# Hybrid decoder step on eight cores: one projection stage, and one stage for all that follows decode attention

**Trace summary.** The page is one execution under the profiler, slowest core; times in us unless marked ns, Lnnn a source line. Parts: engine busy times, 40 slices in busy tenths (PEclk is TensorE's granted clock), DMA queues, the critical chain, the costliest instruction groups (busy, mean ns, idle before and its releaser), DMA issues. The chain is left out here.

```text
span 2668.1 us, 29948 instructions; the slowest of 8 cores (2611.6 to 2668.1 us)
## 1 busy us (share of the span) xinstructions
PE 1726.7 (65%) x10429; PEld 797.5 (30%) x10562; DVE 1086.1 (41%) x1889; ACT 869.2 (33%) x1375; POOL 251.1 (9%) x222
## 2 busy tenths in 40 slices
PE   2589989989985599656667776464312138921295
PEld 1244444444443255311112222123312113410142
DVE  1134234334334010068899998602566300025014
ACT  1133233243232001168888994242100001111003
POOL 2000100100101000001000000001023210330000
PEclk9788787787787799858899999896555568955698
DMA  9611111122110644300000000004200295131833
GB/s 167 104 47 62 52 68 56 45 68 68 48 55 37 134 64 64 42 1 1 1 1 1 1 1 1 0 0 82 49 3 8 65 154 88 32 95 40 220 64 142
DMA packets 90572, 148.73 MB, mean 56 GB/s; under 512 B 17065, under 2 KB 75825, under 8 KB 82618
## 3 DMA queue, kind: packets, MB, share of 16 engines
q0 software_dynamic: 64464, 60.54, 15.8%
q1 hardware_dynamic: 25962, 86.27, 9.6%
HBM read 183.96 MB, written 23.35 MB: 78 GB/s over the span
## 5 line engine op out<-in xcount | busy, mean ns | idle before, releaser
L1093 DVE TENSOR_SCALAR_CACHE_REDUCE mbias<-acc,sm 128x512 bf16<-128x512 f32 (+7 forms) x144 | 376.2, 2613 | 17.9 <-DVE sm L1095 0.7
L976 ACT ACTIVATE Rb<-pq 128x1024 bf16<-128x1024 f32 x288 | 287.4, 1043 | 21.1 <-PE pq L919 15.4
L397 PE MATMUL pq<-W_mv,hT 128*128 128x512 bf16 x1023 | 265.2, 419 | 27.0 <-DMA W_mv<-w_in 26.8
L989 ACT ACTIVATE PT<-pq 128x512 bf16<-128x512 f32 x288 | 175.3, 609 | 173.6 <-PE pq L930 170.5
L751 PE MATMUL pq<-hT2a,Wba 128*128 128x512 bf16 (+1 forms) x1152 | 194.0, 332 | 39.3 <-DMA Wba<-w_in 39.3
L929 PE MATMUL pq<-QT,KTI 128*128 128x512 bf16 x254 | 101.5, 399 | 149.6 <-ACT PT L989 92.6
L760 PE MATMUL pq<-Wbb,hT2b 128*128 128x512 bf16 (+1 forms) x642 | 148.3, 392 | 72.9 <-DMA Wbb<-w_in 72.1
L560 DVE CAST Vaug<-pq 128x512 bf16<-128x512 f32 x64 | 44.3, 693 | 328.6 <-PE pq L397 328.6
L397 PEld LDWEIGHTS pq<-W_mv,hT 128*128 128x128 bf16 x1024 | 108.0, 106 | 170.2 <-issue 125.8
L414 PE MATMUL pq<-W_kv,hT 128*128 128x512 bf16 x481 | 127.1, 423 | 20.0 <-DMA W_kv<-w_in 17.6
L751 PEld LDWEIGHTS pq<-hT2a,Wba 128*128 128x128 bf16 x1152 | 98.1, 99 | 135.2 <-issue 48.1
(11 more groups left out here) (370 smaller groups left out, 2336.5 us busy)
## 6 DMA issues: line engine op xcount, KB each, us to landing
xt<-xk SPq DMA_DIRECT2D x32, 1024.0 KB, 5.9
Wbb<-w_in POOLq DMA_DIRECT2D x16, 1024.0 KB, 15.4
Wba<-w_in POOLq DMA_DIRECT2D x14, 1024.0 KB, 14.9
ypre<-xk SPq DMA_DIRECT2D x8, 1024.0 KB, 18.9
Wbo<-w_out POOLq DMA_DIRECT2D x8, 1024.0 KB, 24.0
y_out<-ypre SPq DMA_DIRECT2D x8, 1024.0 KB
h_scr<-hT SPq DMA_DIRECT2D x9, 512.0 KB, 2.7
hT2a<-h_scr SPq DMA_DIRECT2D x9, 512.0 KB, 12.9
```

What stands on the lines that cost most here:

```text
L397: ins = e.matmul(PB[4][:], lhsT=hT[:, T % 2, c, :], rhs=W_mv[:, c, q * 512:(q + 1) * 512], start=(c == 0), stop=(c == NCH - 1))
L976: relu_w.then_inc(e.activation(Rb[:, (U // 4) % 2, p % 4, :], PQ[U % 2][:], AF.Relu))
L989: eb_w.then_inc(e.activation(PT[:, F % 4, :], PB[5][:, 0:512], AF.Exp, scale=SC_ATT))
L1093: step(e.tensor_scalar(mbias[ab][:, 0:NK], A, sm[:, 3:4], 0.0, op0=ALU.is_ge, op1=ALU.add, accum_out=sm[:, 4:5]))
```

**Timings so far.**

| what | us |
|---|---|
| median of 3 runs (lowest, highest) | 2674.51 (2674.34, 2688.99) |
| the profiled execution | 2669.79 |
| its span, slowest core (cores 0 and 2) | 2668.1 |
| spans of the 8 cores | 2611.6 to 2668.1 |
| TensorE matmul busy | 1726.7 (65%) |
| VectorE busy | 1086.1 (41%) |
| ScalarE busy | 869.2 (33%) |
| POOL busy | 251.1 (9%) |

**Reference program.**

```python
h = rmsnorm(x, norm_w);  p = split(h @ w_in)          # q k v, q_idx k_idx w_idx, z_att | q k v i f, o, z_ml
scores = sum_h relu(q_idx . k_idx) * w_idx            # indexer; causal for the prompt
att = softmax(q . k over the 256 best scores) . v
h_ml = mlstm(q, k, v, i, f)                            # decode: one step on a state C (256x128 a head), n, m
a  = att * silu(z_att)
mo = headnorm(h_ml) * ml_norm_w * sigmoid(o) * silu(z_ml)
y  = rmsnorm(x + concat(a, mo) @ w_out, final_norm_w)  # w_out is 2048 x 2048
```

**Patch.** It moves work between stages and joins stages:

- planB's nine entries become the tail of planA. `MOZ`, `MQS`, `MKS`, `MVS`, `GS` stay in SBUF from there on; the gate product moves along on POOL. Stage 5, with its second read of the tokens, is gone.
- Prompt attention runs its tiles in the order `TI = (0, 2, 4, 6, 7, 5, 3, 1)`: chunks 1, 3, 5, 7, 8, 6, 4, 2 instead of 1 to 8. Position i in all loops now means tile TI[i]. The rule of `merged` is the same.
- At the start of decode attention, ahead of all else on POOL, the first two column groups of w_out are loaded into `WoA` (keys and values of the prompt are freed for it). The other two, `WoB`, are loaded at the start of the last stage. All of w_out then stays.
- Stages 6 to 9 become one block. The output is made tile by tile: `JOBS` takes column groups 0 and 1 of tiles 0 to 2, then groups 2 and 3 of these, then all four groups of tiles 3 to 8. Each tile is mixed shortly ahead (both multiplies on POOL, one buffer `mixml`, three for the transposed rows), normed and stored as soon as its four groups are added; `ypre` has three tiles instead of nine. Decode mLSTM and prompt states are spread between the jobs.

```diff
+                    planA += [("tok8", C_MQ, 512, "MQS", 0, None), ("tok8", C_MK, 512, "MKS", 0, None),
+                             ("tok8", C_MV, 512, "MVS", 0, None), ("tok8", C_MV + 512, 512, "MVS", 512, None), ("tok8", C_MI, 8, "GS", 0, None),
+                             ("tok", C_MO, 512, "MOZ", 0, AF.Sigmoid), ("tok", C_MO + 512, 512, "MOZ", 512, AF.Sigmoid),
+                             ("tok", C_MZ, 512, "ztmp", 0, AF.Silu), ("tok", C_MZ + 512, 512, "ztmp", 512, AF.Silu)]
...
-                    NKB = [4 * i + 4 for i in range(NOWN)]
+                    TI = (0, 2, 4, 6, 7, 5, 3, 1)
+                    NKB = [4 * t + 4 for t in TI]
...
 # decode attention, POOL
+                            for g in range(2):
+                                for hh2 in range(2):
+                                    cs = slice(hh2 * 8, hh2 * 8 + 8)
+                                    wo_in[0].then_inc(e.dma_start(out=WoA[:, g, cs, :], in_=w_out_v[:, cs, g * 512:(g + 1) * 512]), 16)
                             new_z.then_inc(e.memset(kg[:, 2, :], 0.0))
...
 # the joined stage
+        JOBS = ([(t, g) for t in range(3) for g in (0, 1)] + [(t, g) for t in range(3) for g in (2, 3)] +
+                [(t, g) for t in range(3, NT2) for g in range(4)])
...
 # SP
+                st_in.then_inc(e.dma_start(out=NS[:], in_=st_n), 16)      # and MS, BI4, BF4
+                mln_in.then_inc(e.dma_start(out=mlnw_bc[:], in_=mlnorm_w.partition_broadcast(128)), 16)
+                for t in range(2):
+                    hm_in[t].then_inc(e.dma_start(out=hml[:, t, :], in_=hml_scr[t]), 16)
+                for t in range(3):
+                    y_in[t].then_inc(e.dma_start(out=ypre[:, t, :], in_=xrows2(t)), 16)
+                st_in.then_inc(e.dma_start(out=CS[:], in_=st_C.rearrange("s h (a p) d -> p (s h a) d", p=128)), 16)
+                f_in.then_inc(e.dma_start(out=fnw_bc[:], in_=fnorm_w.partition_broadcast(128)), 16)
+                for t in range(2, 5):
+                    w.wait_ge(mix_w, t - 1)
+                    hm_in[t % 2].then_inc(e.dma_start(out=hml[:, t % 2, :], in_=hml_scr[t]), 16)
...
+                for t in range(NT2):
+                    if t + 5 < NOWN:
+                        w.wait_ge(mix_w, t + 4)
+                        hm_in[(t + 5) % 2].then_inc(e.dma_start(out=hml[:, (t + 5) % 2, :], in_=hml_scr[t + 5]), 16)
+                    w.wait_ge(yn_w, t + 1)
+                    dst = y_out[t * 128:(t + 1) * 128, :] if t < NOWN else ys_out
+                    y_o[t % 3].then_inc(e.dma_start(out=dst, in_=ypre[:, t % 3, :]), 16)
+                    if 1 <= t and t + 2 < NT2:
+                        w.wait_ge(y_o[(t + 2) % 3], 16 * ((t + 2) // 3))
+                        y_in[(t + 2) % 3].then_inc(e.dma_start(out=ypre[:, (t + 2) % 3, :], in_=xrows2(t + 2)), 16)
...
 # TensorE
+                turn(0)
+                small_rows()
+                for n, (t, g) in enumerate(JOBS):
+                    if g == 0:
+                        if t + 1 < NOWN:
+                            turn(t + 1)
+                        if t < NOWN:
+                            w.wait_ge(mlt_w, t + 1)
+                        else:
+                            w.wait_ge(mls_w, 1)
+                    w.wait_ge(wo_in[g // 2], 64)
+                    w.wait_ge(yp_w, n - 3)
+                    for fc in range(16):
...
+                    o_mm2.then_inc(ins)
+                    if n == 3:
+                        rows_out(0, 4)
+                    elif n == 5:
+                        rows_out(4, 8)
+                    elif n == 7:
+                        factors()
+                    elif (t, g) == (6, 1):
+                        norms()
+                    elif g == 3 and 4 <= t < NOWN:
+                        state(t - 4)
...
 # ScalarE
+                turned(0)
+                small_rows()
+                gates()
+                turned(1)
+                rows_out(0, 4)
+                turned(2)
+                rows_out(4, 8)
+                w.wait_ge(rr_mm, 1)
+                scb_w.then_inc(e.copy(SCB[:].rearrange("p k m -> p (k m)"), PB[7][:, 128:208]))
+                for t in range(NT2):
+                    squares(t)
+                    if 4 <= t < NOWN:
+                        state(t - 4)
+                    if 3 <= t + 2 < NOWN:
+                        turned(t + 2)
...
 # VectorE
+                gates()
+                for n, (t, g) in enumerate(JOBS):
+                    add(n)
+                    if n == 1:
+                        factors()
+                        normaliser()
+                    elif n == 3:
+                        products(0)
+                        products(1)
+                    elif n == 6:
+                        products(2)
+                        products(3)
+                        rows()
+                    elif (t, g) == (2, 3):
+                        for u in range(3):
+                            norm(u)
+                    elif t >= 3 and g == 3:
+                        norm(t)
+                    elif 3 <= t < 7 and g == 1:
+                        states(t - 3)
```

More of the change, by code:

```diff
@@ L829, in evacA, with gate_product, after @@
                         return copy(out, tview(pb[:, 0:n]))
+                    def gate_product(e, w, ev_a):
+                        def after(g, table):
+                            if planA[g][3] != "ztmp":
+                                return
+                            off = planA[g][4]
+                            for pg, job, on_act, cnt in table:
+                                if pg == g:
+                                    t = job[1]
+                                    w.wait_ge(ev_a, cnt)
+                                    z_w.then_inc(e.tensor_tensor(MOZ[:, t, off:off + 512], MOZ[:, t, off:off + 512],
+                                                                 ztmp[:, (NT2 * (off // 512) + t) % 2, :], op=ALU.mult))
+                        return after
                     def store_new_rows(e, w, table, ev_a, ev_d):
@@ new lines, in build_program @@
+        WoB = sb("WoB", [128, 2, NCH, 512], BF16, st, "right")
+        MLR = sb("MLR", [128, 3, 8, 128], BF16)
+        MLS = sb("MLS", [128, 8, 128], BF16)
+        mlnw_bc = sb("mlnw_bc", [128, 1024], F32)
+        mixml = sb("mixml", [128, 1024], BF16)
+        hml = sb("hml", [128, 2, 1024], F32)
+        ypre = sb("ypre", [128, 3, D], F32)
+        fnw_bc = sb("fnw_bc", [128, D], F32)
+        junk3 = sb("junk3", [128, 512], BF16)
+        sq3 = sb("sq3", [128, NT2, 8], F32)
+        CS = sb("CS", [128, 32, 128], F32)
@@ new lines, in build_program @@
+        NS = sb("NS", [4, 512], F32)
+        MS = sb("MS", [4, 4], F32)
+        BI4 = sb("BI4", [4, 4], F32)
+        BF4 = sb("BF4", [4, 4], F32)
+        sc = sb("sc", [4, 16, 4], F32)
+        SC = sb("SC", [4, 5, 4], F32)
+        Rr = sb("Rr", [4, 5, 4, 4], F32)
+        SCB = sb("SCB", [128, 5, 16], F32)
+        prod = sb("prod", [4, 512], F32)
+        Sel = sb("Sel", [4, 4, 128], BF16)
+        QB = sb("QB", [128, 4, 512], BF16)
+        KB = sb("KB", [128, 4, 512], BF16)
+        CQ = sb("CQ", [128, 32], F32)
@@ new lines, in build_program @@
+        ctmp = sb("ctmp", [128, 8, 128], F32)
+        VT = sb("VT", [128, 8, 4], F32)
+        MZT = sb("MZT", [128, 8, 4], F32)
+        mlnwT = sb("mlnwT", [128, 8], F32)
+        HS = sb("HS", [128, 4, 4, 2], F32)
+        H2 = sb("H2", [128, 4, 4, 2], F32)
+        DV = sb("DV", [128, 4, 4, 2], F32)
+        tot = sb("tot", [128, 16], F32)
+        NSn = sb("NSn", [4, 512], F32)
+        Cn = sb("Cn", [128, 2, 2, 128], F32)
+        nrow = sb("nrow", [1, 4, 128], F32)
+        mrow = sb("mrow", [4, 1], F32)
@@ new lines, in build_program @@
+        st_in, sd, g1_w, e1_w, g2_w, e2_w = (sig(n) for n in ("st_in", "sd", "g1_w", "e1_w", "g2_w", "e2_w"))
+        ms_w, ns_w, rr_w, cs_w, m_o, d_o = (sig(n) for n in ("ms_w", "ns_w", "rr_w", "cs_w", "s_out", "w_mq"))
+        rr_mm, scb_w, sel_w, qk_mm, qb_w, vt_mm, vt_w, wn_mm, wn_w = (
+            sig(n) for n in ("rr_mm", "scb_w", "sel_w", "qk_mm", "qb_w", "vt_mm", "vt_w", "wn_mm", "wn_w"))
+        h2_w, hn_mm, tot_w, rt_w, mls_w = (sig(n) for n in ("h2_w", "hn_mm", "tot_w", "rt_w", "hTd"))
@@ new lines, in build_program @@
+        hm_in, hm_w, mix_w, mx_mm, mlt_w = [sig("x_in0"), sig("hml_o")], sig("hm_w"), sig("mix_w"), sig("mx_mm"), sig("mlt_w")
+        mln_in, mls_z = sig("nw_in"), sig("cst_dve")
+        ct_mm, cn_w2, mr_w, st_out = sig("c_mm"), sig("cst_w"), sig("hTa"), [sig("w_kig"), sig("w_kv")]
+        f_in, y_in = sig("gc_in"), [sig("out_kv0"), sig("out_ki0"), sig("h_in")]
+        y_o = [sig("h_out"), sig("scr_o"), sig("i128_in")]
+        o_mm2, yp_w, sq_w, ss_w, rc_w, yn_w = (sig(n) for n in ("pj_mm", "ev_d", "sq_act", "sqa_w", "rms_dve", "hbf_w"))
```

620 lines of the change are left out of this document (261 added, 359 removed).

**Effect.** Faster: a run takes 5.2% less time than it did.

The changed kernel takes 2547.3 us (median of 4 runs, 2522.9 to 2604.9) against 2677.5 for the kernel before, ratio 0.948 [0.940, 0.955]. That is 38 us above the predicted 2509.5, inside its range. The profiled execution took 2543.5 us, its span 2541.9: 126 us less than before, where the sum of the prediction had 165.

The account below looks back on a forecast made before the run. VectorE's threshold searches bound prompt attention; decode attention is one chain, later stages mostly wait. Projection -20, attention -34, early load +12, joined stage -123 make -165: 2505 profiled, 2509.5 us as median, range 2465 to 2565.

Parts of the forecast that it names:

- Projection: Merged projection: the second stage's 223.4 us go, the nine added entries cost 203.6; gain 20 us.
- Attention: Prompt attention in the new tile order: 634.9 us instead of 670.0; gain 34 us.
- The pair's price of 0.46 us: Prompt attention: time each score pair adds when run between key blocks beside a search, 0.46 us.
- Rival 2: Prompt attention: the new order gives nothing, score pairs cost full price among many keys, +47 us, total 2556; chance 0.10.
- Early load: Start of decode attention: half of w_out loaded ahead of the index-key gathers delays them; loss 12 us.
- Joined stage: Stages 6 to 9 as one block: 203 us instead of 326.3; gain 123 us.
- First wait: Joined stage's start: third output job waits for the third tile's mLSTM row, mix and transposes until 44 us.
- Jobs: Joined stage: 34 output jobs of 16 matmuls at 3.49 us each, 118.5 us.
- Small steps: Joined stage, TensorE between jobs: transposes, broadcast rows, factors, prompt states and the fourth tile's wait, 31 us.
- Rival 1: Joined stage starts sooner and hides its small steps: 173 us instead of 203, total 2479; chance 0.15.
- Rival 3: Joined stage at half clock: 34 jobs at 1.2 GHz cost another 118 us, total 2628; chance 0.08.
- Rival 4: Joined stage: three x buffers act as one, 46 us a tile, total 2770; chance 0.02.

Follow-up runs that it names:

- all four edits: Changed kernel with index-key gathers ahead of the WoA loads, decode states issued late, small steps rearranged and dense projection entries first: 2409.5 us, ratio 0.9239.
- two edits worth 15 us each: Changed kernel with decode states and final norm's weights issued last (joined stage 215.8 us), or with state matmuls and ScalarE's copies rearranged (215.7 us).

**Why the prediction was right or wrong.**

**Projection, 20 forecast, 14 measured** (8 to 23 alone): mechanism right, two terms mis-sized. The prediction gave the added entries one wait of 15.6 us and then the 58.7 us run of small entries as before. The first wait came out at 17.75 (2.2 more), and the run at 63.3 (4.6 more); the rest came 1 us shorter. The run holds four waits for weights, and three of them are longer than before. Neither bound, the wait gone or a second one like it, came about. What the prediction did not see at all is that the order of the entries decides: it took over the 58.7 us with the wait of 17.2 in them. 33 us lay in the order, more than the merging gained.

**Attention, 34 and 30**: the mechanism held, and only the end was short by 5 us. Up to the end of the search of 8 chunks 365.3 (365.4), step with search 6 108.7 (109.7), step with search 4 80.7 (78.7), the rest 86 (81). The pair's price of 0.46 us, the one free choice, was right: free pairs would have made the step with search 6 95.0 us, pairs at full price 127. The old order put back and the new order alone both show the same gain. Rival 2 is out.

**Early load, 12 and 20**: the mechanism (gathers queued behind loads, a chain without cover) held and the price was short. The loads took the forecast 20 us (21.2), but the sum let the gather follow in 9. It took 22.8 from issue to read, and was issued 4.8 us later than before, because a table that VectorE waits for first landed after 10.7 us, against 5.4 with the gathers first. The forecast read was near 30 us, the measured one at 37.0, and 19.4 of the 19.7 us that decode attention lost are its distance from 17.6.

**Joined stage, 203 forecast, 228 measured**: the mechanism held in the main, and three of four terms were too small.
- First wait, 44 forecast, 53 measured: the step said "third row near 38" from the bandwidth of the bytes queued before it. But the row isn't queued with them, it is issued once SP is free, and SP was held 29.67 us by an issue. The step took an issue to cost nothing; the 5.31 us behind `CS` in the kernel before, which its rows did not take in, spoke against that. Moving the states off and freeing the gates took 19.5 us away. Freeing the gates alone left the third job at 52.4 us, where the kernels that leave the stage as it is have it at 52.7 to 56.2. The prediction had put the gates at 37 and the row's chain at 44, and the sum rightly went by the row. Both came late: the states landed 41 us in, and the row was issued at 36.
- Jobs, 118.5 forecast, 128.1 measured. The prediction took all 34 at the pace of the old stage, which ran at 0.99 of full clock. Here the granted clock was 0.92 over the stretch, since it fell behind the longer waits. This term had no price for the clock.
- Tail, 9.5 forecast, 9.3 measured: held.
- Small steps, 31 forecast, 38 measured (165.9 from the third job to the last matmul, less 128.1): 28.7 of waits and 9 of small matmuls. The four prompt states were priced 13 with all; their waits alone are 17.8, since ScalarE reaches them only behind the tile's squares. For the fourth tile 5 were set on its x row's load: VectorE does wait 5.5 us for it, but that hardly reaches TensorE. What TensorE lost there is 7.5 us to ScalarE's copy of the transposed rows. The x row stands right behind: with that copy moved, it costs TensorE 6.1 us, and 7.4 with all four edits.
- Rival 1 is out: the small steps were not hidden. Its 173 is not reached by all edits together either (208.8).

**Clock and buffers.** Rival 3 is out as a whole: the granted clock was 0.95, 0.83, 0.89 and 0.93 in the four stretches of the jobs, so 2.4 GHz for most of it. A small part of it came true: behind the start and four of the five longer waits the first output matmuls ran at 1.2 GHz, and that makes up 8 of the 9.6 us by which the jobs were under-priced. "0.95 or more" held in one of the four stretches. The Trainium skill ("TensorE: Matmul & The Clock Gate", Part 1) has activity release a throttled default; the trace agrees, with half clock right behind those waits and full clock after the first matmuls. Rival 4 is out: 19 us a tile for the last six ((2532 - 2418)/6), not 46.

**Landing of the states.** By the row of ten MB it was 31 us, measured 41 (2355.6 less 2314.5). The rule of the Trainium skill ("DMA: Bandwidth & Descriptors", Queues, rings and completion order), read as equal bytes for both queues, gave 50: the measured landing lies midway, so neither held as it was read.

**What to carry to other kernels.**

When stages are merged, price the queues and not only the bytes: a load put ahead of small, urgent transfers delays them (20 us here, more than the 17 it saved later), and a row behind a slow issue is late by that issue. Look up in the old trace how long the issue behind each transfer took (here 5.31 us behind `CS`). Order the entries so that the long compute runs while the weights of the short ones are fetched; here that was worth 33 us, twice the merging. And count each small step of a dense stage by what it waits for in the other engine's order, since one wait removed uncovers the next (two edits worth 15 us each gave 26). Count the clock too: most of the waits here also slowed the matmuls behind them, by 1 to 2 us each time.

**What was not expected of the hardware.**

- One issue on SP's queue took 29.67 us (29.01 in the kernel with the gates freed, 13.13 where it stands last), against 0.85 for the issue of `CS` ahead of it. The same load took 0.45 us to issue behind 9 MB of x tiles. `CS` goes in 4096 pieces of 512 bytes by its shape, which the trace of the kernel before counts as some 1030 packets of about 2 KB; that the number of pieces is what holds the issue behind it was not tried.
- Loads on POOL's queue also slowed a table of 64 KB on SP's: 10.7 us to landing against 5.4.
- The stretch up to the first projection's old entries takes 1124 us on one chip and mostly 1060 to 1065 on three others (1081 and 1089 in two profiled executions), with the same code; the kernel before is 58 us shorter there as well. The granted clock differs: from 200 to 400 us and from 400 to 600 us it was 0.80 and 0.82 on the first chip, 0.94 in both in the changed kernel run again. Why it was lower there stays open.
